# Sums of squares in a two-layer hybrid decoder step: added over feature tiles by VectorE before one TensorE product with ones, and exchanged between the two engines in the last norm of a layer

## What was changed

In the state-space norm VectorE squares four tiles as before, then adds tiles 2 and 3 onto 0 and 1 and tile 1 onto 0, and TensorE does one product with ones in place of four; four of the sixteen fills behind these products now stand ahead of the wait for the squares. In the latent norms VectorE adds the second tile of each pair onto the first, and TensorE does one product for each norm in place of two. At the end of a layer the sum of region 1 goes from VectorE (`add_squares(1)`) to eight products with ones, the sum of region 2 from eight products to VectorE (`add_squares(2)`, which follows `onto_state(2)`), the two `keep_warm` products go away, and ScalarE squares region 2 ahead of the root of region 1.

```diff
--- before.py
+++ after.py
@@ -704,9 +704,10 @@
                         mm = pe.matmul(K.ps[:, 4 + j, 256 * q:256 * q + 256], xw[own, 2, c0:c0 + P],
                                        bmask[own, g].rearrange("p b n -> p (b n)"), start=True, stop=True)
                 mm.then_inc(s("ssd_state"), 1)
+            F.products(pe, 4)
             pe.wait_ge(s("ssd_sq"), 1)
-            sum_over_partitions(K, pe, K.ps[:, 0, 0:T], [zs[:, q, :] for q in range(4)]).then_inc(s("ssd_ss"), 1)
-            F.products(pe, 16)
+            sum_over_partitions(K, pe, K.ps[:, 0, 0:T], [zs[:, 0, :]]).then_inc(s("ssd_ss"), 1)
+            F.products(pe, 12)
 
         @block.vector
         def _(dve):
@@ -784,7 +785,9 @@
             pair_y(2)
             pair_y(3)
             dve.wait_ge(s("ssd_pair"), 4)
-            v.tensor_tensor(zs, K.proj[:, Z0:Z0 + 4, :], K.proj[:, Z0:Z0 + 4, :], ALU.mult).then_inc(s("ssd_sq"), 1)
+            link(v.tensor_tensor(zs, K.proj[:, Z0:Z0 + 4, :], K.proj[:, Z0:Z0 + 4, :], ALU.mult))
+            link(v.tensor_tensor(zs[:, 0:2], zs[:, 0:2], zs[:, 2:4], ALU.add))
+            v.tensor_tensor(zs[:, 0], zs[:, 0], zs[:, 1], ALU.add).then_inc(s("ssd_sq"), 1)
 
             dve.wait_ge(s("h0_loaded"), 16)
             dve.wait_ge(s("ssd_state_p"), 1)
@@ -1290,7 +1293,9 @@
         @block.vector
         def _(dve):
             v, link = nc.vector, lambda ins: K.vc.link(dve, ins)
-            v.tensor_tensor(sq[:, :, :], C, C, ALU.mult).then_inc(s("mla_sq"), 1)
+            link(v.tensor_tensor(sq[:, :, :], C, C, ALU.mult))
+            pairs = sq[:, :, :].rearrange("p (a b) t -> p a b t", b=2)
+            v.tensor_tensor(pairs[:, :, 0], pairs[:, :, 0], pairs[:, :, 1], ALU.add).then_inc(s("mla_sq"), 1)
             dve.wait_ge(s("mla_root"), 1)
             link(v.reciprocal(rstd[:, :, :], rstd[:, :, :]))
             for c in range(4):
@@ -1380,8 +1385,8 @@
             pe.matmul(K.ps[0:ROPE, 2, 0:T], K.turn[:, :], K.krope[0:ROPE, :], start=True, stop=True).then_inc(s("krope_turned"), 1)
             F.products(pe, 6)
             pe.wait_ge(s("mla_sq"), 1)
-            sum_over_partitions(K, pe, K.ps[:, 0, 0:T], [sq[:, 0], sq[:, 1]])
-            sum_over_partitions(K, pe, K.ps[:, 1, 0:T], [sq[:, 2], sq[:, 3]]).then_inc(s("mla_ss"), 1)
+            sum_over_partitions(K, pe, K.ps[:, 0, 0:T], [sq[:, 0]])
+            sum_over_partitions(K, pe, K.ps[:, 1, 0:T], [sq[:, 2]]).then_inc(s("mla_ss"), 1)
 
             pe.wait_ge(s("lru_w_loaded"), 16)
             for n in range(8):
@@ -2203,7 +2208,7 @@
 
         last_pick, to_tokens = pick[:, 1, :, 2:4, :], pick[:, 0].rearrange("p r e c -> p (r e c)")[:, 0:T]
         tmp = K.gate_up[:, 2, 0, :].rearrange("p (k t) -> p k t", k=KD)
-        squares, rstd = K.gate_up[:, 3, 0, 0:SEQ], end_rstd(K)
+        squares, rstd = K.gate_up[:, 3, 0, 0:T], end_rstd(K)
         ALL = 16 * (PAIRS // 2)
 
         def features(r):
@@ -2389,15 +2394,15 @@
                     mm = pe.matmul(features(r)[:, k, :], y[:, LAST % 2, k * P:(k + 1) * P], to_tokens[:, t0:t0 + n],
                                    start=False, stop=(k + 1 in opens(r) or k == KD - 1))
                 mm.then_inc(s("tail_products"), 1)
-            for r, (t0, n) in enumerate(REG[:2]):
-                pe.wait_ge(s("tail_sums"), r + 4)
-                pe.matmul(K.ps[:, HT + r, t0:t0 + n], K.ones[:, :], squares[:, t0:t0 + n], start=True, stop=True
-                          ).then_inc(s("tail_products"), 1)
-            keep_warm(K, pe, X, 2)
-            pe.wait_ge(s("x_squared"), 3)
-            for k in range(KD):
-                mm = pe.matmul(K.ps[:, HT + 2, SEQ:T], K.ones[:, :], K.h[:, k, SEQ:T], start=(k == 0), stop=(k == KD - 1))
-            mm.then_inc(s("tail_products"), 1)
+            for r, (t0, n) in enumerate(REG):
+                if r == 1:
+                    pe.wait_ge(s("x_squared"), 2)
+                    for k in range(KD):
+                        mm = pe.matmul(K.ps[:, HT + 1, t0:t0 + n], K.ones[:, :], K.h[:, k, t0:t0 + n], start=(k == 0), stop=(k == KD - 1))
+                else:
+                    pe.wait_ge(s("tail_sums"), 4 + r // 2)
+                    mm = pe.matmul(K.ps[:, HT + r, t0:t0 + n], K.ones[:, :], squares[:, t0:t0 + n], start=True, stop=True)
+                mm.then_inc(s("tail_products"), 1)
 
         @block.vector
         def _(dve):
@@ -2512,8 +2517,8 @@
             weigh(2)
             onto_state(1)
             add_squares(0)
-            add_squares(1)
             onto_state(2)
+            add_squares(2)
             v.tensor_scalar(R.pos[:, :, :], R.pos[:, :, :], -float(CAP), None, ALU.add)
             for r, (t0, n) in enumerate(REG):
                 dve.wait_ge(s("scalar_tail"), r + 4)
@@ -2563,8 +2568,8 @@
             square(0)
             square(1)
             root(0)
+            square(2)
             root(1)
-            square(2)
             root(2)
```

## The program it belongs to

```python
def rmsnorm(x, g):
    y = xf * lax.rsqrt(jnp.mean(xf * xf, axis=-1, keepdims=True) + RMS_EPS)
    return y * g
...
# token mixer A (state space): 512 features
y_a = rmsnorm(y.reshape(bsz, T, SSD_INNER) * jax.nn.silu(z), lp['ssd_norm_g'])
...
# token mixer C (latent attention): 256 and 256 features
q = rmsnorm(qd, lp['mla_q_norm_g']) @ lp['mla_w_uq']
c_kv = rmsnorm(kvd, lp['mla_kv_norm_g'])
...
def decoder_layer(x, c, pos, lp, lb, st):
    h = rmsnorm(x, lp['norm1_g']) * (1.0 + sc1) + sh1      # 1024 features
    y, new = token_mixers(h, pos, lp, lb, st)
    x = x + g1 * y
    h = rmsnorm(x, lp['norm2_g']) * (1.0 + sc2) + sh2
    x = x + g2 * hier_moe(h, lp)
    return x, new
# behind the second layer: a last rmsnorm of x with final_norm_g
```

## Where the time went without the edit

| what | value |
|---|---|
| median of three runs | 1851.13 us (1849.76 to 1853.37) |
| profiled execution: its time, its span | 1850.89 us, 1848.8 us |
| mean granted TensorE clock, share of full speed | 0.974 |
| TensorE busy | 1739.8 us (94%) |
| VectorE busy | 735.9 us (40%) |
| ScalarE busy | 383.9 us (21%) |
| granted clock from 1825.0 to 1831.0 us | 1.00 |
| granted clock from 1831.0 to 1833.5 us | 0.57 |
| granted clock from 1833.5 to 1839.5 us | 0.50 |

### Profiler output for the unedited kernel

The page is one execution under the profiler, slowest core; times in us unless marked ns, Lnnn a source line. Parts: engine busy times, 40 slices in busy tenths (PEclk is TensorE's granted clock), DMA queues, the critical chain, the costliest instruction groups (busy, mean ns, idle before and its releaser), DMA issues. The chain is left out here.

```text
span 1848.8 us, 22617 instructions
## 1 busy us (share of the span) xinstructions
PE 1739.8 (94%) x8522; PEld 1057.0 (57%) x8522; DVE 735.9 (40%) x1559; ACT 383.9 (21%) x658; POOL 86.7 (5%) x103
## 2 busy tenths in 40 slices
PE   6999999989899979999999999999989899999997
PEld 3666666756557744433466666676665576543334
DVE  2153174757333342221235242666553243332214
ACT  1023022224230031111111222222441301211112
POOL 0000000011000001111000000000110000111110
PEclk9999998999999999999999999999999899999998
DMA  9566443352676958999855654314447574599994
GB/s 351 189 213 235 160 124 117 96 183 90 207 250 237 384 199 346 424 421 423 314 204 191 210 192 146 117 61 133 155 132 249 199 292 192 202 420 424 424 420 156
DMA packets 116078, 438.14 MB, mean 237 GB/s; under 512 B 19450, under 2 KB 60698, under 8 KB 88706
## 3 DMA queue, kind: packets, MB, share of 16 engines
q1 hardware_dynamic: 94786, 413.28, 60.1%
q10 hardware_dynamic: 12256, 13.19, 2.1%
q0 software_dynamic: 8928, 10.22, 1.6%
HBM read 428.53 MB, written 30.41 MB: 248 GB/s over the span
## 5 line engine op out<-in xcount | busy, mean ns | idle before, releaser
L402 PE MATMUL ps<-s_proj_and_h,w_in_tiles 128*128 128x320 f32 x1280 | 350.2, 434 | 0.1
L402 PEld LDWEIGHTS ps<-s_proj_and_h,w_in_tiles 128*128 128x128 f32 x1280 | 241.8, 190 | 113.6 <-issue 15.2
L193 PE MATMUL ps<-s_proj_and_h,w_in_tiles 128*128 128x320 f32 x960 | 283.7, 444 | 8.8 <-PEq L1461 6.5
L2347 PE MATMUL ps<-s_proj_and_h,t_ex_xf 128*64 128x512 f32 x1024 | 228.4, 599 | 3.1 <-DMA s_proj_and_h<-w_gate_up 1.4
L193 PEld LDWEIGHTS ps<-s_proj_and_h,w_in_tiles 128*128 128x128 f32 x960 | 181.1, 194 | 87.5 <-issue 22.1
L2347 PEld LDWEIGHTS ps<-s_proj_and_h,t_ex_xf 128*64 128x64 f32 x1024 | 74.7, 138 | 147.0 <-issue 146.0
L1950 PE MATMUL ps<-s_proj_and_h,w_merge 128*128 128x320 f32 x512 | 139.2, 435 | 0.0
L1950 PEld LDWEIGHTS ps<-s_proj_and_h,w_merge 128*128 128x128 f32 x512 | 98.2, 192 | 41.1 <-issue 1.2
L2372 PE MATMUL ps<-w_down_slots,t_ex_hf 128*64 128x512 f32 x512 | 116.9, 599 | 2.5 <-DVE t_ex_hf L2494 1.0
L2492 DVE TENSOR_TENSOR t_ex_hid<-t_ex_hid,ps 128x256 f32<-128x256 f32 x32 | 13.5, 421 | 234.7 <-ACT t_ex_hid L2540 234.7
L217 PE MATMUL ps<-s_k_causal,s_k_ones 128*128 128x320 f32 x190 | 70.7, 520 | 6.1 <-PEq L1829 3.4
(11 more groups left out here) (489 smaller groups left out, 1975.8 us busy)
## 6 DMA issues: line engine op xcount, KB each, us to landing
s_proj_and_h<-w_gate_up SPq DMA_DIRECT2D x56, 2048.0 KB, 21.4
w_in_tiles<-w_in SPq DMA_DIRECT2D x140, 512.0 KB, 3.7
w_down_slots<-w_down SPq DMA_DIRECT2D x60, 1024.0 KB, 19.0
w_mod_panels<-w_mod SPq DMA_DIRECT2D x32, 1024.0 KB, 7.9
page_keys<-pages_k SPq DMA_DIRECT2D x128, 144.0 KB, 3.4
s_proj_and_h<-w_gate_up SPq DMA_DIRECT2D x16, 1024.0 KB, 19.6
w_merge<-w_branch SPq DMA_DIRECT2D x14, 1024.0 KB, 5.1
s_proj_and_h<-w_mod SPq DMA_DIRECT2D x8, 1024.0 KB, 15.5
```

The costliest lines, as they stand in the source:

```text
L193: mm = pe.matmul(K.ps[:, self.BANKS[i % 2], 0:T], self.win[:, j, k, :], K.h[:, k, :], start=(k == 0), stop=(k == KD - 1))
L402: mm = pe.matmul(K.ps[:, n % BANKS, 0:T], win[:, j, k, :], K.h[:, k, :], start=(k == 0), stop=(k == KD - 1))
L2347: mm = pe.matmul(K.ps[rows, GU, :], xf[:, k, rows], K.gate_up[:, j, k, :], start=(k == 0), stop=(k == KD - 1))
```

## Timing with the edit

The edit hardly moved the run time (-0.35%).

Over twenty executions each, the changed kernel took 1847.66 us (1835.91 to 1858.39) and the kernel before 1853.37 us (1849.45 to 1861.94). The ratio is 0.9965, with a 95% interval from 0.9948 to 0.9982; times 1853.4 us that is 6.5 us faster, 3.3 to 9.6 us. The time lies above the range that was forecast. The profiled execution of the changed kernel took 1849.29 us.

A forecast was written before the change was run, and what follows sets the result against it. TensorE, almost gapless, bounds the first two parts; a VectorE, ScalarE and TensorE chain bounds a layer's end. Gains of 5.35 us a layer, 10.7 us for two, give 1840.4 us; less 0.8 us absorbed, 1841.2 us, range 1837.5 to 1846.5 us.

The forecast's parts named there:

- State-space norm: Sum behind the state-space squares: three products fewer at 0.55 us each, fills and state store 1.65 us earlier a layer.
- VectorE's two additions: State-space norm: about 1.3 us by the rate of 1.49 us for 1280 columns, just fitting into VectorE's waits for TensorE.
- Latent norms: Sums behind the latent squares: two products fewer, 1.1 us a layer; one more VectorE addition of 0.8 us is hidden.
- End of a layer: Region 1's eight products, about 3.7 us, run beside VectorE's work on region 2; the last reciprocals end 2.6 us earlier.
- The warming products: Without them, half-speed clock into the next layer's projection; with VectorE late in both state-space stages, about 1855 us; slower: chance 0.03.
- Sum of 10.7 us: Whole kernel: 1.65 + 1.1 + 2.6 = 5.35 us a layer, 10.7 us for two, giving 1840.4 us.
- what later waits absorb: Whole kernel: 0.8 us of the summed gain taken off as lost in later waits, giving 1841.2 us.

The follow-up runs named there:

- first two parts alone: Two kernels, each the kernel before with only one edit: the state-space norm's (ratio 1.0001) or the latent norms' (ratio 1.0003).
- the sums taken three times: Two kernels, each the kernel before with eight more products with ones a layer: in the state-space norm (ratio 1.0033) or the latent norms (1.0025).

## Review

### Why the prediction was wrong on the size, and what held

The main cause of the 6.5 us is the exchange of the sums at the end of a layer: that part alone made the kernel 5.0 us faster (ratio 0.9973, 0.9958 to 0.9989). From the addition of region 1 (the second 128 tokens) to the state up to the last reciprocal it took 11.6 to 13.0 us, 12.1 in the mean, in the twelve ends of a layer that the traces hold without the exchange, and 9.2 to 9.9 us, 9.6 in the mean, in the eight with it. The chain is shorter since VectorE's 1.9 us sum of region 1 is out of it and the eight products that take its place run beside VectorE's work on region 2.

Point by point:

- State-space norm, three products fewer worth 1.65 us a layer, VectorE's two additions hidden: held up to the end of the stage. In the mean of all traces the stretch from the squares to the next stage fell from 21.5 to 19.9 us, 1.6 us. The second batch of outer products of this stage starts 5.57 us behind the first with the additions and without. The additions took 0.82 and 0.49 us, the 1.3 us of the forecast, though the rate that it names (1.49 us for 1280 columns) gives 1.1 us.
- Latent norms, two products fewer worth 1.1 us a layer: held. The reciprocal came 6.06 us behind the squares in place of 7.14 us, in every trace without a slow stretch there.
- End of a layer, 2.6 us: held in the mean, 2.5 us, and partly by luck. The number was worked out from the second layer, with eight products of 3.7 us at the slow clock (1.2 in place of 2.4 GHz); they took 3.2 us, and the gain was 2.1 us in the first layer and 2.8 us in the second, in the means of the traces.
- The warming products, whose removal was named as the strongest way to the other side: no such loss came, since the kernel with the exchange alone and without them was 5.0 us faster. With the whole change and the two products put back the time was 5.0 us (0.2 to 10.0) below before, against 6.5 us without, so a cost of 1 or 2 us is not ruled out.
- Sum of 10.7 us, less 0.8 us for what later waits absorb, from 1851.13 us to 1841.2 us: this step failed. The three stretches add up to 2 x (1.6 + 1.1 + 2.5) = 10.4 us in the traces, and the time fell by 6.5 us. So the term for what is absorbed later, put at 0.8 us, was 3.9 us, and the time that the gain was subtracted from was 2.2 us too low.

Where the difference went is known in part.

First, the starting point. The forecast subtracted from a median of three, 1851.13 us; twenty executions of the same kernel gave 1853.37 us. That alone is 2.2 us of the miss, and with the range moved up by as much (1839.7 to 1848.7 us) the measured 1847.66 us would lie in it. And the range was laid around three times that lay within 3.6 us, while single executions of the changed kernel spread over 22.5 us. What makes most of the spread is how long TensorE's clock stays at 1.2 GHz in place of 2.4 GHz. Fastest, a middle and slowest of the twenty, with the time at the slow clock worked out as 2 x (1 - mean clock) x span:

| time, us | mean granted clock | at the slow clock, us |
|---|---|---|
| 1835.91 | 0.979 | 77.0 |
| 1847.31 | 0.974 | 96.0 |
| 1858.39 | 0.967 | 122.5 |

A straight line through all twenty gives 0.48 us for each us at the slow clock and leaves 2.3 us of the standard deviation of 5.9 us. So the clock is not all of it: two executions with the same mean clock, 0.974, took 1842.30 and 1850.73 us. Many of the slow stretches begin at or just behind a place where TensorE is idle between stages (in the kernel before TensorE is idle for 3.6 us from 289.5 us, and the clock is low for 10.2 us from 291.9 us), but which of these places, and how much of the work behind them, differs between executions of one program. In the changed kernel's trace the clock was low for 10.2 us at the start of the second layer, and the first tile came 12.57 us behind the last reciprocal; with sixteen page numbers of the sync queue read one stage later, and the rest the same, for 3.4 us, and it took 9.43 us. The Trainium skill, in "TensorE: Matmul & The Clock Gate", Part 1, says that the monitor behind this clock runs freely and does not restart with the kernel, so that the same kernel meets it at another point each time. The traces agree: unchanged code before the first state-space squares took 271.4 us with 6.8 us at the slow clock in one trace and 276.2 us with 17.1 us in another.

Second, a load of cached keys by the sync queue, the third in the stage of the prompt's attention. In the first layer its issue took 1.65 us in place of 0.33 us in the changed kernel, and the sync queue ends that stage, 2.7 to 4.2 us behind TensorE. From the squares of the latent norms to the sample stage (the next one, the attention of the sample tokens) it took 85.57 us after and 85.15 us before, though the products in between had ended 1.06 us sooner. That costs about 1 us, once: from the first page load of that stage in the first layer to the sample stage it took 28.0 to 28.5 us in the four traces with a long issue, and 27.0 to 27.6 us in the four without (the two with the page numbers read later left out, as the sync queue doesn't end the stage there). The long issue stood in all three traces of kernels with the whole change and in those of its first two parts alone, and in none of the kernel before, with or without the page numbers read later, of the exchange alone and of the sums taken three times. In each of the five a 16 KB transfer of the DMA queue that the profile calls "q8 instruction" starts within 0.2 us of this issue, and in none of the other five one within 7 us. So the issue is long where instructions are being loaded. That the load is the cause is not shown, as no run moved it on purpose, and why it falls there in these kernels is open.

Third, the clock behind the shortened stretches. The gains above were read up to the end of a stage, and in most of these places the clock is low at the start of the stage behind it. Followed further, less of them is left:

- From the squares of the state-space norm to a fixed VectorE instruction some 21 us into the next stage it took 42.5 us in the mean of the traces with four products (the sum taken three times left out), and 41.8 us with one: 0.7 us less, where 1.6 us were read before. The slow stretch at the start of that next stage was 10.2 us long in all eight cases with one product, and in the twelve without 10.2 us in five and 6.8 us in seven.
- From region 1's addition in the first layer to the first tile of the second layer's projection it took 21.4 us in the mean of the six traces without the exchange and 20.3 us in the four with it: 1.1 us less, where 2.1 us were read up to the last reciprocal. The slow stretch behind it was 3.4 us long in all six, and 10.2, 6.8, 3.4 and 0 us in the four (the last with the warming products put back). TensorE also waited there for a weight tile, 0.85 and 1.78 us in two of the four and 0.41 us in one of the six.

With 0.5 to 1.0 us a layer for the latent norms up to the sample stage and 2.8 us for the second layer's end, the traces leave 6 to 7 us of the 10.4 us, which is what the times show. This is an estimate from one trace of each kernel, made after the fact: eight of eight against five of twelve has a chance of about one in a hundred if the change had no part in it and the cases are independent, and no run was made to test it.

Fourth, the times of the parts. With eight products more a layer in either place the traces show 4.3 us more a layer, 8.6 us in all, and the times rose by 6.1 us (1.9 to 10.4) and by 4.6 us (0.6 to 8.7). An estimate that takes the clock out, the span of each execution times its mean granted clock, narrows this: 7.2 us more (5.2 to 9.1) and 7.9 us more (6.1 to 9.7), so most of the added TensorE time does reach the end. By the same estimate the whole change is worth 7.3 us (6.1 to 8.5, against the 81 executions of the kernel before whose clock is on record), the state-space part alone 1.5 us (0.4 to 2.6) and the exchange alone 2.0 us (0.9 to 3.1), the rest of its gain going with less time at the slow clock; for the latent norms' part alone nothing can be seen (0.6 us more, from 1.2 us less to 2.4 us more). In the times as they are, each of the first two parts alone was worth nothing that can be seen, with intervals of 3 to 4 us to either side.

That the sync queue ends the prompt's attention stage was not seen in the forecast. It mattered little to this change, since that queue starts when the stage starts and so moves with what is saved ahead of it. But it holds nearly as much as the change brings: reading its last sixteen page numbers one stage later took 5.6 us off the kernel before (ratio 0.9970, 0.9949 to 0.9992) and brought the changed kernel to 1842.06 us.

### What to carry to other kernels

A product that is taken out of a full TensorE stream shortens its stage by the rate of the products around it, and a sum moved beside another engine's work takes its own time out of the chain; both could be read from rows here, the first to 0.1 us. The step from there to the time of the whole kernel is the uncertain one. Follow the gain past the end of its stage, into the stretch where the clock has fallen, before it is added up: here 1.6 us at the stage's end were 0.7 us a stage later. Lay the range by the spread of single executions (half of the time at the slow clock is lost), not by three times that happen to agree. And where a stage ends on a barrier, look at what each queue does last in it, register loads included: the engine with 94% busy time waited 3 to 4 us here for sixteen small loads in a queue that counts as idle.

### What the runs showed that was not expected

- Executions of one program on one core spread by 1.2% (1835.91 to 1858.39 us), most of it through the granted clock, with means from 0.967 to 0.979.
- The sync queue read sixteen page numbers from SBUF in 8.7 us, 0.55 us each: a register load of 0.27 us and a step of 0.15 us, and gaps.
- Of the 1280 page-key issues of the ten traces 33 took more than 0.8 us where 0.33 us is usual. 28 of these 33 started within 0.5 us of a transfer of the instruction queue q8; of all 1280, 57 did.
- Adding eight full products with ones a layer moved the mean granted clock from 0.9739 to 0.9748 and 0.9750, within its scatter.
